# A two-block hybrid layer on one core: six gate tiles computed in the state-space stage, decays behind the scaled input, and the last squares added by TensorE

**Profile.** The page is one execution under the profiler, slowest core; times in us unless marked ns, Lnnn a source line. Parts: engine busy times, 40 slices in busy tenths (PEclk is TensorE's granted clock), DMA queues, the critical chain, the costliest instruction groups (busy, mean ns, idle before and its releaser), DMA issues.

```text
span 1503.2 us, 18196 instructions
## 1 busy us (share of the span) xinstructions
PE 1414.7 (94%) x7447; PEld 1144.6 (76%) x7447; DVE 742.7 (49%) x1374; ACT 561.4 (37%) x858; POOL 72.0 (5%) x93
## 2 busy tenths in 40 slices
PE   5989998998999999999998898798999999999998
PEld 3677886887778888888887776577887777777886
DVE  3476443734544333333347675665535555554353
ACT  4451224221333222223233724524225555556231
POOL 3003101310000000000000000000000000000000
PEclk8899998999999999999999989889999999999999
DMA  9232334221613333333332312313343323332321
GB/s 353 71 113 85 99 107 121 81 72 57 210 47 115 95 96 97 98 92 102 91 102 71 113 44 87 94 43 98 84 113 85 85 79 90 85 85 70 99 84 56
DMA packets 220684, 145.33 MB, mean 97 GB/s; under 512 B 7837, under 2 KB 210834, under 8 KB 220090
## 3 DMA queue, kind: packets, MB, share of 16 engines
q1 hardware_dynamic: 217136, 133.48, 30.5%
q10 hardware_dynamic: 3466, 10.70, 2.1%
HBM read 141.98 MB, written 2.18 MB: 96 GB/s over the span
## 4 chain that ended last, share of the span: by engine, by line
PE 82%; DVE 8%; ACT 5%; SPq 2%; issue 2%; DMA 1%; POOL 0%; ACTq 0%; DVEq 0%
PE bank L793 23%; PE bank L795 22%; PE bank L794 22%; PE bank L1069 2%; PE bank L1089 1%; PE bank L949 1%; PE bank L935 1%; ACT w_hi L1164 1%; PE bank L946 1%; PE bank L1078 1%; DVE w_lo L1573 1%; SPq L732 1%; PE bank L831 1%; DVE s_csB L1820 1%; PE bank L1026 1%
## 5 line engine op out<-in xcount | busy, mean ns | idle before, releaser
L1573 DVE TENSOR_TENSOR w_lo<-raw,w_hi 128x1024 fp32r<-128x1024 f32 (+2 forms) x202 | 243.5, 1208 | 390.8 <-ACT w_hi L1164 389.7
L793 PE MATMUL bank<-a_hi,w_hi 128*128 128x512 f32 (+2 forms) x744 | 300.5, 404 | 6.0 <-DVE a_lo L1563 3.1
L795 PE MATMUL bank<-a_hi,w_lo 128*128 128x512 f32 (+2 forms) x744 | 293.4, 394 | 0.0
L794 PE MATMUL bank<-a_lo,w_hi 128*128 128x512 f32 (+2 forms) x744 | 293.4, 394 | 0.0
L793 PE MATMUL bank<-b_hi,w_hi 128*128 128x512 f32 x616 | 253.5, 411 | 7.6 <-DVE b_lo L1559 4.4
L795 PE MATMUL bank<-b_hi,w_lo 128*128 128x512 f32 x616 | 245.1, 398 | 0.0
L794 PE MATMUL bank<-b_lo,w_hi 128*128 128x512 f32 x616 | 244.9, 398 | 0.0
L1164 ACT ACTIVATE w_hi<-raw 128x1024 fp32r<-128x1024 f32 (+2 forms) x202 | 208.5, 1036 | 85.7 <-PE bank L795 73.3
L793 PEld LDWEIGHTS bank<-a_hi,w_hi 128*128 128x128 f32 (+2 forms) x744 | 140.8, 189 | 41.5 <-issue 10.4
L795 PEld LDWEIGHTS bank<-a_hi,w_lo 128*128 128x128 f32 (+2 forms) x744 | 140.5, 189 | 31.9 <-issue 0.3
L794 PEld LDWEIGHTS bank<-a_lo,w_hi 128*128 128x128 f32 (+2 forms) x744 | 141.1, 190 | 28.7
(11 more groups left out here) (349 smaller groups left out, 1694.2 us busy)
## 6 DMA issues: line engine op xcount, KB each, us to landing
raw<-in_w_in SPq DMA_DIRECT2D x100, 512.0 KB, 3.7
raw<-in_w_ada SPq DMA_DIRECT2D x24, 512.0 KB, 4.3
raw<-in_w_gate SPq DMA_DIRECT2D x22, 512.0 KB, 3.6
raw<-in_w_up SPq DMA_DIRECT2D x22, 512.0 KB, 3.7
early<-in_w_ada SPq DMA_DIRECT2D x16, 512.0 KB, 10.4
raw<-in_w_out SPq DMA_DIRECT2D x16, 512.0 KB, 3.9
raw<-in_w_down SPq DMA_DIRECT2D x16, 448.0 KB, 3.7
late<-in_w_ada SPq DMA_DIRECT2D x8, 512.0 KB, 8.2
```

Source lines behind the costliest of these rows:

```text
L793: mm(o, hi_k, x_hi, start=t.start and first_k, stop=False)
L794: mm(o, hi_k, x_lo, start=False, stop=False)
L795: last = mm(o, lo_k, x_hi, start=False, stop=t.stop and last_k)
L1573: tt(w_lo[s][:, 0:size], raw[s][:, 0:size], w_hi[q][:, 0:size].bitcast(F32), ALU.subtract).then_inc(ev("w_split"), 1)
```

**Timings so far.**

| what | value |
|---|---|
| time, median of 3 runs | 1501.8 us (1498.69 to 1502.99) |
| profiled execution, its own time | 1504.45 us |
| its span in the profile | 1503.2 us |
| TensorE busy (matmul) | 1414.7 us, 94% |
| VectorE busy | 742.7 us, 49% |
| ScalarE busy | 561.4 us, 37% |
| GpSimd busy | 72.0 us, 5% |
| mean granted TensorE clock | 0.968 |
| mean DMA traffic | 97 GB/s |

**Computes.**

```python
def _hybrid_layer(x, ...):
    h = _rmsnorm(x, pre_g)
    proj = jnp.einsum('bld,de->ble', h, w_in)
    z_ssm, xbc, dt_raw, q, k, v, f_raw, z_att, g_ssm, g_att = jnp.split(proj, _offsets(IN_SPLITS), axis=-1)
    ...
    # chunked state-space sum, 16 heads in 4 groups, chunks of 128
    xdt = (xs * dt[..., None])
    decay = jnp.exp(jnp.where(causal, seg, -jnp.inf))
    cb = jnp.einsum('bclgn,bcsgn->bclsg', cc, bc)
    y_diag = jnp.einsum('bclsgr,bcsgrp->bclgrp', cb[..., None] * decay, xdt)
    to_end = jnp.exp(da_cs[:, :, -1:] - da_cs)
    states = jnp.einsum('bcsgn,bcsgrp->bcgrpn', bc, xdt * to_end[..., None])
    ...
    yg = yg * lax.rsqrt(jnp.mean(yg * yg, axis=-1, keepdims=True) + RMS_EPS)
    ...
    o = _forgetting_attention(heads(q), heads(k), heads(v), log_f)
    y_att = o * jax.nn.silu(z_att)
    p_ssm = jnp.einsum('ble,ed->bld', y_ssm, w_branch_ssm)
    p_att = jnp.einsum('ble,ed->bld', y_att, w_branch_att)
    merged = jax.nn.sigmoid(g_ssm) * p_ssm + jax.nn.sigmoid(g_att) * p_att
    out = jnp.einsum('bld,de->ble', merged, w_out)
    return x + _rmsnorm(out, post_g)
```

**Patch.** The first six `ga` tiles are computed as extra fill of the first three state-space groups, two each; their sigmoids go through one staging tile to DRAM and come back before they are used, four at the start of the attention stage and two between the `wba` tiles. The two other gate tiles stay as fill at the end of the attention units, and nothing stands between the `wba` tiles any more. In each state-space group the differences and exponentials of the decay matrices move into a step of their own behind the scaled input `xde`, and ScalarE forms the small exponent `tend` first. The VectorE additions of the squares before three column sums are left out, and TensorE accumulates the two parts instead. In the delta-rule stage one `z` tile moves ahead of the first chain, and the turn of an adaLN row waits for up to 14 quanta behind its product, not 6.

```diff
-SG = 4
+SG = 6
+EARLY_GATES = (2, 2, 2)
...
-    out = [("s_rows", g), ("s_silu", g), 3, ("s_ends", g), 5, ("s_turn", g), 8, ("s_kv", g), 5]
-    out += [("s_mix", g, h) for h in range(HPG)] + [8, ("s_y", g), 2, ("s_gate", g, 0), ("s_gate", g, 1), 4]
-    return out + [("s_sq", g), 4, ("s_sum", g), 5, ("s_spread", g), 2]
+    out = [("s_rows", g), ("s_silu", g), 3, ("s_ends", g), 5, ("s_turn", g), ("s_decays", g), 10, ("s_kv", g), 4]
+    out += [("s_mix", g, h) for h in range(HPG)] + [8, ("s_y", g), 2, ("s_gate", g, 0), ("s_gate", g, 1), 8]
+    return out + [("s_sum", g), 5, ("s_spread", g), 2]
...
             if t.kind == "ada":
+                if t.j == 0 and turns:
+                    turns[-1] = (min(turns[-1][0], len(quanta) - 1), turns[-1][1])
                 quanta.append([("ada", n)])
                 if t.j == KD - 1:
                     quanta[-1].append(("ada_row", t.i))
-                    turns.append((len(quanta) + 6, t.i))
+                    turns.append((len(quanta) + 14, t.i))
...
-        self.weave([2, ("ab_scan",), 20, ("ab_turn",), 2],
-                   self.dense([t._replace(bank=b) for t, b in zip(qkv(1), (4, 5, 0))]))
-        self.turn = 1
-        self.weave(gdn_steps(0), self.dense(mixed(by_bank(others(0) + others(1) + qkv(2) + qkv(3)), ada(0) + ada(1))))
+        self.weave([2, ("ab_scan",), 26, ("ab_turn",), 4],
+                   self.dense([t._replace(bank=b) for t, b in zip(qkv(1) + others(0)[:1], (4, 5, 0, 1))]))
+        self.turn = 2
+        self.weave(gdn_steps(0), self.dense(mixed(by_bank(others(0)[1:] + others(1) + qkv(2) + qkv(3)), ada(0) + ada(1))))
...
-        for g, ts in enumerate((xbc(1) + gs(1), z2(1) + xbc(2), z2(2) + xbc(3))):
+        gates = [tile("ga", mt) for mt in range(KD)]
+        own = [[gates.pop(0) for _ in range(n)] for n in EARLY_GATES]
+        for g, ts in enumerate((xbc(1) + own[0] + gs(1), z2(1) + own[1] + xbc(2), z2(2) + own[2] + xbc(3))):
             self.weave(ssm_steps(g), in_turn(ts))
...
-            fill += qkv2(i + 1) if i + 1 < NP_ else [gates.pop(0) for _ in range(SG - 1)]
+            fill += qkv2(i + 1) if i + 1 < NP_ else gates
             fill.append(tile("za", i))
-        fill.append(gates.pop(0))
...
-            tail += [tile("wba", mt, mov="b")] + ([gates.pop(0)] if gates else [])
+        tail = [tile("wba", mt, mov="b") for mt in range(KD)]
...
-        def column_sums(b_, acc, signal):
+        def column_sums(b_, parts, signal):
             for t in range(NT):
-                ins = mm(bank[b_][:, t:t + 1], acc[:, cc(t)], ones[:, 0:1], start=True, stop=True)
+                for n, part_ in enumerate(parts):
+                    ins = mm(bank[b_][:, t:t + 1], part_[:, cc(t)], ones[:, 0:1], start=n == 0, stop=n == len(parts) - 1)
...
         def step_s_sum(g):
-            pe.wait_ge("y_sq", g + 1)
-            column_sums(2, ysq[0], "s_sums")
+            pe.wait_ge("y_sq1", 2 * g + 2)
+            column_sums(2, ysq, "s_sums")
...
             elif t.kind == "ga":
-                act.wait_ge("att_val", i - SG + 1)
-                do(sgm[i % SG][:], b_[:], ACT.Sigmoid).then_inc(ev("ga_sig"), 1)
+                if i >= kept_gates:
+                    do(sgm[gate_slot(i)][:], b_[:], ACT.Sigmoid).then_inc(ev("ga_sig"), 1)
+                    return
+                act.wait_ge("gate_stored", 16 * i)
+                do(gstage[:], b_[:], ACT.Sigmoid).then_inc(ev("ga_sig"), 1)
+                act.wait_ge("ga_sig", i + 1)
+                nc.scalar.dma_start(gate_scratch[i], gstage[:]).then_inc(ev("gate_stored"), 16)
...
+        def gate_back(i):
+            nc.scalar.dma_start(sgm[gate_slot(i)][:], gate_scratch[i]).then_inc(ev(f"gate_back{gate_slot(i)}"), 16)
...
         def step_s_ends(g):
             act.wait_ge("s_rows_in", 16 * (g + 1))
             act.wait_ge("s_y", 2 * g)
+            act.wait_ge("tend_diff", g + 1)
+            do(tend[:], tend[:], ACT.Exp).then_inc(ev("tend"), 1)
             do(Ch[:], csB[:], ACT.Exp).then_inc(ev("c_exp"), 1)
             act.wait_ge("s_state", (NT - 1) * g)
             do(dec[:], last, ACT.Exp).then_inc(ev("dec"), 1)
-            act.wait_ge("tend_diff", g + 1)
-            do(tend[:], tend[:], ACT.Exp).then_inc(ev("tend"), 1)
+
+        def step_s_decays(g):
             for h in range(HPG):
                 act.wait_ge("cs_diff", HPG * g + h + 1)
                 do(csB[:, h, :], csB[:, h, :], ACT.Exp).then_inc(ev("cs_exp"), 1)
...
             tt(tend[:], last, cscols[:, :, g * HPG:(g + 1) * HPG], ALU.subtract).then_inc(ev("tend_diff"), 1)
+
+        def step_s_decays(g):
             dve.wait_ge("dec", g + 1)
...
-        def step_s_sq(g):
-            dve.wait_ge("y_sq1", 2 * g + 2)
-            tt(ysq[0][:], ysq[0][:], ysq[1][:], ALU.add).then_inc(ev("y_sq"), 1)
```

More of the change, by code:

```diff
@@ L59 @@
            "cs_diff": ("dti", HG), "s_mixed": ("lt", HG), "c_decayed": ("at", HG), "s_state": ("gbe", HG),
-           "s_kept": ("qd", HG), "s_skip": ("gl_diff", HG), "s_gated": ("kdec", HG), "y_sq": ("vb", HG),
+           "s_kept": ("qd", HG), "s_skip": ("gl_diff", HG), "s_gated": ("kdec", HG),
            "s_scaled": ("x_inv", HG * (LEVELS - 1)), "prob_one": ("vn", HG * (NT - 1)), "t_mask": ("state", HG * (NT - 1)),
@@ L68 @@
              "scaled": ("x_scaled", NT), "sums": ("xr_turned", KD), "a_rounded": ("xr", KD)}
-    FOLLOWS = {**GDN, **ROWS, **MIX, **ONCE, **INPUT}
+    LOADS = {"gate_back0": ("g_rows_in0", 64), "gate_back1": ("g_rows_in1", 64), "gate_back2": ("x_in", 64),
+             "gate_back3": ("vec_in", 16 * 19), "gate_stored": ("scratch_in", 64)}
+    FOLLOWS = {**LOADS, **GDN, **ROWS, **MIX, **ONCE, **INPUT}
     def __init__(self, nc):
@@ L378, in build @@
         self.run(self.dense(qkv2(0)))
-        gates = [tile("ga", mt) for mt in range(KD)]
         fill = []
         for i in range(NP_):
-            fill += qkv2(i + 1) if i + 1 < NP_ else [gates.pop(0) for _ in range(SG - 1)]
+            fill += qkv2(i + 1) if i + 1 < NP_ else gates
             fill.append(tile("za", i))
-        fill.append(gates.pop(0))
         fill = [t._replace(bank=(n + 1) % 2) for n, t in enumerate(fill)]
-        self.add(("t_rows", 0), ("t_mask", 0))
+        self.add(("t_rows", 0), ("t_mask", 0), ("gates_back",))
         for u in range(ATT_UNITS + 2):
@@ L404, in build @@
             self.run(q)
-        tail = []
-        for mt in range(KD):
-            tail += [tile("wba", mt, mov="b")] + ([gates.pop(0)] if gates else [])
+        tail = [tile("wba", mt, mov="b") for mt in range(KD)]
         self.run(self.dense([t._replace(bank=n % 2) for n, t in enumerate(tail)]))
@@ L547, in program @@
     tend, dec = (F(n, (P, NT, HPG)) for n in ("tend", "dec"))
-    gate_at = (nc.sbuf_usable_end - 4 * KD * T) // LINE * LINE
+    gstage = F("gstage")
+    gate_at = (nc.sbuf_usable_end - 4 * KD * T) // 32 * 32
     assert sw.at <= gate_at
@@ L564, in program @@
     cw.at = max(cw.at, tw.at)
-    mval = cw.take("mval", [P, T])
+    mval = PT[0]
     fin = nc.alloc_sbuf_tensor_at("fin", [P, KD, T], F32, offset=fin_at)
@@ L573, in program, with gate_slot @@
     scratch = nc.dram_tensor("row_scratch", [3 * HS, T], F32).ap()
+    gate_scratch = nc.dram_tensor("gate_scratch", [KD, P, T], F32).ap()
+    kept_gates = sum(EARLY_GATES)
+    def gate_slot(i):
+        if i >= kept_gates:
+            return i - kept_gates + SG - (KD - kept_gates)
+        return i % (SG - (KD - kept_gates))
     def v3(t, a=NT):
@@ L620, in ada_bank, with squared_no @@
         return 6 if v == 1 else 7
-    sums_before = {"n2": 0, "nf": KD - 1, "post": 2 * (KD - 1)}
+    adds_of = {"n2": KD - 2, "nf": KD - 1, "post": KD - 2}
+    sums_before = {"n2": 0, "nf": KD - 2, "post": 2 * KD - 3}
+    def squared_no(key, k):
+        return {"n2": 0, "nf": KD, "post": 2 * KD}[key] + k + 1
     def bank_read(n):
@@ L852, in step_norm_sum @@
         def step_norm_sum(key):
-            pe.wait_ge("sq_sum", sums_before[key] + KD - 1)
-            column_sums(NORM_BANK, acc_of[key], "sums")
+            pe.wait_ge("sq_sum", sums_before[key] + adds_of[key])
+            if adds_of[key] == KD - 1:
+                column_sums(NORM_BANK, [acc_of[key]], "sums")
+            else:
+                pe.wait_ge("squared", squared_no(key, KD - 1))
+                column_sums(NORM_BANK, [acc_of[key], sq_of[key][(KD - 1) % 2]], "sums")
         def step_norm_spread(key):
@@ L861, in step_nf_sum @@
             pe.wait_ge("wsq_sum", KD - 1)
-            column_sums(3, hval, "nf_sum")
+            column_sums(3, [hval], "nf_sum")
         def step_nf_spread():
@@ L1274, in step_evac @@
                 act.wait_ge("o_gated", i - 1)
+                act.wait_ge("scratch_in", 32)
+                act.wait_ge("ab_turned", 1)
                 do(sz[i % 2][:], b_[:], ACT.Silu).then_inc(ev("z_silu"), 1)
@@ L1301, in step_evac @@
             elif t.kind == "ga":
-                act.wait_ge("att_val", i - SG + 1)
```

(37 more changed lines are left out.)

**Estimate beforehand.** The prediction took TensorE as the bound, starved where its fill runs out. Its terms, 31 + 12 + 19 - 8 - 7 - 2 = 45 us (35 to 55 us saved), led to 1456 us, range 1438 to 1474.

**Outcome.** The edit saved 1.1% of the run time.

The changed kernel takes 1483.5 us (median of 4 runs, 1479.62 to 1490.14), against 1501.3 us before: a ratio of 0.9886 with a 95% interval of 0.9856 to 0.9916, 18 us faster. The prediction was 1456 us, 1438 to 1474. The profiled execution took 1479.62 us, its span is 1478.4 us, and the mean granted clock is 0.980, against 0.968 in the profiled execution before. That execution of the kernel before (1504.45 us) was slower than its timed runs, and this one of the changed kernel was its fastest, so the two spans lie 24.8 us apart where the medians lie 18 apart. Over 21 executions the kernel before had a mean clock of 0.968 to 0.975, the changed kernel 0.972 to 0.980 in four.

What follows compares the result with a forecast made beforehand.

Steps and rivals of the forecast that it cites:

- both waits should close, 31 us: State-space groups: TensorE's waits for the scaled input (21.5 us) and the added squares (9.6 us) would both close, 31 us gained.
- the way to slower: State-space groups: late decays hold each group's outputs instead, clock stays 0.91, kernel takes 1508 us; chance of slower 0.02.
- The adaLN turns and the scan: Delta-rule stage: later adaLN turns and the longer first weave aim at waits of 7.9 and 3.9 us, some 12 us.
- the tile taken from the delta rule's first chain: Delta-rule stage: one tile less as fill in the first chain, a loss of 1 to 2 us.
- The clock: State-space and delta-rule stretches: half to three quarters of 22 and 9 us lost clock returns, 15 to 23 us gained.
- The extra column sums: Second halves of column sums, at most 1.9 us for each of four groups and two norms: about 8 us lost.
- the open end of the attention: Last attention units lose their fill, so maxima, exponentials, scaling and turning lie open once: 6 to 8 us lost.
- The stores and loads of the gates: Moving the early gates to DRAM and back would go unnoticed, at a DMA share of 0.27.

**Why the prediction was wrong: the direction held, the size did not.**

**The main cause.** The kernel became 18 us faster (1501.3 to 1483.5) because two gate tiles more in each of three state-space groups gave TensorE work while VectorE and ScalarE ran the group's chain. With the gate tiles alone added to the kernel before, it took 1480.0 us where the kernel before took 1502.1: 22 us. TensorE's waits for the scaled input and for the squares, which the change aimed at, fell from 31.1 to 13.8 us in that run. The edits to the delta-rule stage brought 9 us more (1471.2). The move of the decays behind the scaled input took 9 us back: with everything but that move the kernel took 1474.1 us, with it 1483.5 (the ratios to the kernel before, 0.9811 and 0.9886, have intervals that do not touch); alone, on the kernel before, the move made it 4 us slower (ratio 1.0026, interval 1.0013 to 1.0039).

**The step that failed: "both waits should close, 31 us".** The prediction gave the change 21.5 us for the scaled input and 9.6 us for the squares. Both did close, to 0.2 us and nothing, but 18.1 us opened at the outputs of the groups, which had not waited before. Of 31 us, 13 were won, so this term alone lacks 18 of the 27 us between the 45 us foreseen and the 18 measured. The gate tiles alone had left 13.8 us of these waits, less than the 18.3 left with the move added. The prediction had named this as the way to slower, that the wait only moves, and gave it almost no weight; it was what happened to more than half of that term. The sum counted how much earlier the scaled input would be ready, and did not follow the chain from there to the next step that TensorE waits for. In one group of the changed kernel, the small exponent's difference starts at 901.58 us, the scaled input ends at 911.92 and the last mixed product at 930.79: 10.3 and 29.2 us. With the decay step put back early and all else as changed, the same three are 906.50, 920.76 and 930.59: 14.3 and 24.1 us. The move won 3.9 us up to the scaled input and lost 5.1 us up to the outputs.

**Why the chain grew.** Each engine takes its instructions in the order of the plan. With the decays late, ScalarE came to their exponentials before VectorE had formed the differences, stood there 3.42 us in that group (0.94 us with the step put back early), and a finished tile and two weight roundings waited behind; VectorE in turn stood 3.55 and 2.15 us for those roundings, with the states, whose products had ended over 8 us before, behind them. The Trainium skill, "TensorE: Matmul & The Clock Gate", in the specifications at its head, gives ScalarE and VectorE a strictly first-in, first-out queue; the trace agrees, with the finished tile left standing for those 3.42 us. Part of the loss is ScalarE's tables of functions: 21 loads of 1.283 us in the state-space groups, 13 before. With a plain copy for the early gates' sigmoid 17 loads were left, and the wait at the outputs fell from 18.1 to 15.0 us. The move itself brings six loads, two in each of the last three groups, and no run took those out. But in the first group of the run with the copy no table was loaded between the small exponent and the outputs, ScalarE stood 6.16 us at the decays' exponentials, and TensorE waited 4.1 us for the mixed products, as it did in the changed kernel (4.2). So the wait arises without the loads too. The Trainium skill, "ScalarE: Activation LUTs", section "What ACT_TABLE_LOAD costs", gives 1283 ns for a load and about 2.66 us for a whole switch. The load agrees to the nanosecond; the whole switch does not: an exponential ends at 916.32, the load runs from 916.34 to 917.62, and the next activation starts at 917.63, so a switch took 1.3 us here.

**The fill behind the outputs was not free either.** Moving five shares of fill from behind the outputs to ahead of them removed the wait at the outputs, and 10.2 us came up at the column sums; 1480.2 us is not told apart from 1483.5. Here a change of the shares alone moved the wait within a group and took 8 us off the sum. More fill took more: 31.1 to 13.8 us with the gate tiles alone.

**The adaLN turns and the scan: 12 us foreseen, 1.5 gained at those waits.** An adaLN row is turned by TensorE some quanta behind its product, and the change asked for up to 14 quanta, not 6. The adaLN waits are 8.4 us, as before (7.9). The longest, 5.3 us, is the last row of its list, where `quanta[min(at, len(quanta) - 1)]` puts the turn behind the last quantum whether 6 or 14 is asked for. This can be read in the kernel before, and was not. The scan's wait fell from 3.9 to 1.9 us. Yet the delta-rule edits brought 8.9 us in the runs. The prediction had 12 us of gain and up to 2 us of loss there, for the tile taken from the delta rule's first chain, so its sum for these edits came out close, but by luck. The chain did not wait longer: its waits for two of VectorE's results (`g_k`, `g_vn`) fell from 5.8 to 1.9 us. In the profiles without and with these edits TensorE's idle time fell by 3.9 us and its busy time by 4.8, for the same number of matmuls. Which of the edits brought it was not taken apart.

**The clock.** The prediction expected 15 to 23 us back, of 22 us lost in the state-space stretch and 9 in the delta rule's, and put 19 into its sum. By its own measure (the missing share of the clock times the length of the stretch) the changed kernel still loses 11 us in the state-space stretch (0.04 x 280) and 9 in the delta rule's, whose clock stayed at 0.97: about 11 us came back, an estimate from clocks of two digits. In the state-space stretch the clock rose from 0.91 to 0.96; with the decays early it is 0.99 from 830 to 1090 us, where the changed kernel has 0.96. So part of what the late decays cost is clock: behind a wait of 4.95 us the granted clock was 0.50 from 931 to 933 us, the lower level, and four matmuls took 0.67 us there, but 0.39 us at a clock of 1.00 where nothing had been waited for. The Trainium skill, "TensorE: Matmul & The Clock Gate", Part 1, names two levels of the clock, 1.2 and 2.4 GHz, the lower one after idle time; the trace agrees, with a clock of 0.50 behind that wait.

**What held.** The extra column sums and the open end of the attention are small costs, both smaller than thought. The 48 extra matmuls made the column sums busy for 13.1 us, not 9.0 (8.0 with the gate tiles alone), so they cost 4 to 5 us where 8 were foreseen (and the prediction's own 1.9 us for each of four groups and two norms add up to 11). The attention's wait rose from 0.6 to 3.9 us, where 6 to 8 were foreseen. The stores and loads of the gates delayed TensorE nowhere directly: no wait of TensorE names them. One of them does hold ScalarE, 2.98 us up to 925.53 us, where the second gate tile of a group waits for the one staging tile to be stored.

**The sum, step by step.** Kernel before 1502.1 us; gate tiles alone 1480.0; with the delta-rule edits 1471.2; with the column sums, new shares and the small exponent (`tend`) first 1474.1; with the late decays 1483.5. The first three come from one chip; beside the last two the kernel before took 1501.4 and 1501.3 us. Whether the step from 1471.2 to 1474.1 costs anything stays open, as the intervals of the ratios overlap. The prediction's terms, as the profiles show them, are 13 us at the two waits, 1.5 at the turns and the scan, 4 at the delta rule's chain and 11 of clock, less 4 for the sums and 3 for the attention: 22 us, an estimate, where the two profiles lie 24.8 apart and the medians 18. Without the late decays the change would have stood at the upper end of the range given.

**What to carry to other kernels.**

Where a wait of the busiest engine is to be closed by moving work behind it, follow the moved work to the next step that needs it, and through every in-order queue on the way, before its price is taken off: here 21.5 us went and 18.1 came. In this kernel work put in as fill was worth more than an earlier start: the gate tiles alone took the waits of the state-space chain from 31.1 to 13.8 us, the move alone left 32.4. And when an edit changes a distance that a `min` limits, look where the limit stands.

**What the runs showed of the hardware that had not been expected.**

The waits at the outputs in the changed kernel, 4.1 to 4.9 us each, were all four followed by matmuls at the lower clock, 0.50 for 3 to 6 us; four matmuls that took 0.39 us at a clock of 1.00 took 0.67 us in such a stretch. So the price of such a wait in a dense stretch is more than its length. The mean clock also differs between executions of one kernel: the four of the changed kernel had 0.980, 0.979, 0.979 and 0.972, and took 1479.62, 1483.44, 1483.48 and 1490.14 us, a spread of 0.7% that follows the clock. In the profiles of three kernels that do not differ up to there (the changed one, the one with the decay step put back early, the one with five shares of fill moved), the last column sums of the first block began at 780.7, 788.0 and 780.6 us; from 90 to 240 us their granted clocks were 0.99, 0.95 and 0.99. So the kernel with the decays early was the faster one with a slower first block.
